# Branch projections as three products of rounded high and low parts, in a one-layer streaming encoder kernel

## The chip, the cores and the metric

The kernel is one launch on one core of a Trainium2 chip. The metric is the device time in microseconds of that core. Times of a kernel are given as the median of several executions; one further execution was taken by the hardware profiler, and all rows of a trace come from that one.

## The reference, cut to what matters

The reference is one layer of a hybrid encoder for 256 prompt tokens, 16 meta tokens in front of them, and 64 sample tokens: an input projection, windowed attention beside a gated linear recurrence, a merge of the two branches, an output projection with a layer norm, and a mixture of 16 experts. The part that the change touches is the merge:

```python
def merge_branches(attn, rnn, gl, w_pa, w_pr, w_o):
    g = jax.nn.sigmoid(gl)
    g_attn, g_rnn = g[..., :D_MODEL], g[..., D_MODEL:]
    return (g_attn * (attn @ w_pa) + g_rnn * (rnn @ w_pr)) @ w_o
```

`attn` has 512 features, `rnn` 1,024, and all widths out are 1,024. `gl` is part of the input projection. 320 tokens go through the merge (256 + 64; the meta tokens are left out there).

## The kernel before

**Weights in units.** All weights of the mixer come through a ring of three slots (`RING = 3`) on SP's DMA queue, as 32 units of 256 output columns with 1,024 input rows, 1 MB each. Units 0 to 2 are query, key and value, 3 to 6 and 8 to 11 the two inputs of the recurrence, 7 its small gates, 12 to 27 the merge, 28 to 31 the output projection. The merge units come in four blocks p = 0, 2, 4, 6 of four units each: the first gate (`ga`), the second gate (`gr_gate`), the attention projection (`pa`, only 512 input rows, so half a unit, loaded by two DMAs), and the recurrent projection (`pr`). A unit holds two channels of 128 output columns. Unit u is loaded into slot u % 3 when unit u - 3 has been consumed, that is, when TensorE's last product of it is done. Unit 31 has a slot of its own, which lies over the first of the buffers named below.

**Split products.** The input projection and the gates are not multiplied in F32. ScalarE casts a unit to `float32r` (`high_of`, line 511) into one of two high buffers, VectorE writes the rest, unit minus high part, as `float32r` into one of three low buffers (`low_of`, line 516), and TensorE forms three products with the same split of the activations: high x high, high x low, low x high (`chan_split`, lines 786 to 788). The list `SPLIT` names the units that are treated so, in order. `high_of` for the nth unit of the list waits until the unit has landed and until unit n - 2 of the list is consumed. The attention and recurrent projections are F32 products straight from the slot (`chan`, line 799), 4 products for each attention channel and 8 for each recurrent one, of 128 x 128 by 320 columns.

**The order around the merge.** Each engine's program is written out by hand. After the last attention step VectorE runs `gelu_cubes(1)`, the low part of unit 13 and `branch(1)` (lines 1478 to 1482), which finishes the recurrent output `rnnT`, then copies the tail of the states (`tail_staged`). ScalarE runs the high part of unit 13 and a tanh over the gelu's input (line 1161). Then, for each block: ScalarE takes each gate channel from PSUM with a tanh (line 1205) and after the four of them makes the high parts of the two gate units of the next block. VectorE multiplies each tanh by its projection (line 1520), makes the low parts in between, and adds the two branches into `merged` (line 1527). TensorE runs ga, gr_gate, pa, pr of a block, two channels each, in that order, and after the last block waits for `merge_made` and starts the output projection (line 950), which it forms for three row tiles and two halves.

PSUM: a ring of four banks `M` in the order of the fills, so a channel's bank is needed again four channels later.

**SP's queue.** From unit 18 on, SP issues a part of an expert's weights (2 MB) behind every second unit: gate, up and down of expert 0, gate and up of expert 1, and down of expert 1 behind unit 29. The slots of the experts lie over the scratch memory of the mixer. The third expert's weights are issued when the output projection is done; afterwards each expert's slot is reloaded when the expert three before it has been read.

Of the kernel before, what the change touches and what calls it, by code (L numbers as in the profile page):

```python
# [7 lines left out]
F32 = mybir.dt.float32  # L8
F32R = mybir.dt.float32r
I32 = mybir.dt.int32  # L10
ALU = mybir.AluOpType
# [4 lines left out]
P = 128  # L16
D = 1024
KD = D // P
SEQ, DEC, META = 256, 64, 16
NTOK = SEQ + DEC  # L20
# [22 lines left out]
TW = TP + GAP + DEC  # L43
# [14 lines left out]
UNIT = KD * 256  # L58
RING = 3
U_QKV, U_XR, U_RG, U_GR, U_MERGE, U_OUT = 0, 3, 7, 8, 12, 28  # L60
NUNIT = 32

SPLIT = [*range(U_RG), *range(U_GR, U_MERGE)] + [u for u in range(U_MERGE, U_OUT) if (u - U_MERGE) % 4 < 2]
SPLIT_AT = ((9, 0), (10, 1), (11, 3))
# [121 lines left out]
CHUNKS = 5  # L186
# [57 lines left out]
def build(nc, t, outs):  # L244
    (y_prompt, y_sample, meta_k, meta_v, win_k, win_v, conv_p, h_p, new_k, new_v, conv_s, h_s) = outs
    with ExitStack() as ctx:
        def sb(name, shape, dt=F32):
            return ctx.enter_context(nc.sbuf_tensor(name, shape, dt))

        def sem(name):  # L250
            return ctx.enter_context(nc.semaphore(name))
# [4 lines left out]

        HALF_Z = KD // 2 * (NALL + META)
        with ExitStack() as under:
# [3 lines left out]
            lower("under_slots", 2 * EXP - HALF_Z, F32)  # L262
            z_low_0 = lower("z_low_0", HALF_Z)
            low_t = lower("weights_low", RING * UNIT)
            high_t = lower("weights_high", 2 * UNIT)
            z_low_1 = lower("z_low_1", HALF_Z)
            lower("under_rest", EXP - (RING + 2) * UNIT - HALF_Z + 3 * D, F32)
            z_high = lower("z_high", 2 * HALF_Z)
        slots = sb("expert_slots", [P, 3 * EXP])
        NWORK = 3 * D + KD * (NALL + META) + 2 * KD * NTOK + 4 * NTOK + 160  # L270
# [27 lines left out]

        scr = Area(slots, 0, 2 * EXP - HALF_Z)

# [7 lines left out]
        kW, kS = scr.take(P), scr.take(P)  # L308
        prob = [scr.take(4, 272), scr.take(4, 272)]
        pT = scr.take(3, 512)  # L310
        xpad = scr.take(KD, XPAD)
        xc = scr.take(KD, TW)
        dec = scr.take(KD, TW)
# [30 lines left out]
        zh = z_high[:, :].rearrange("p (k n) -> p k n", n=NALL + META)  # L344
        rnnT = area.take(KD, NTOK)
        attnT = area.take(4, NTOK)
        merged = area.take(KD, NTOK)
        z1T = rnnT

# [92 lines left out]
        gelu_sq, gelu_cube, gelu_tanh, gelu_done = [sem(f"gelu_{n}") for n in ("sq", "cube", "tanh", "done")]  # L442
        rnn_made = sem("rnn_made")
        tail_staged = sem("tail_staged")
# [56 lines left out]
        def split_order(u):  # L501

            return SPLIT.index(u)

        def high_of(eng, u):

            n = split_order(u)
            unit_loaded(eng, u)
            if n >= 2:
                unit_consumed(eng, SPLIT[n - 2])  # L510
            nc.scalar.copy(high[n % 2], ring[u % RING]).then_inc(high_made, 1)  # L511

        def low_of(eng, u, unit_engine=nc.vector):

            eng.wait_ge(high_made, split_order(u) + 1)
            unit_engine.tensor_tensor(low[u % RING], ring[u % RING], high[split_order(u) % 2], ALU.subtract)\  # L516
                .then_inc(low_made, 1)
# [12 lines left out]
        def _(sp):  # L530
# [69 lines left out]
            for u in range(EARLY, NUNIT):  # L600
                unit(u)
                part, odd = divmod(u - EARLY, 2)
                if not odd and part < 5:
                    expert_part(*divmod(part, 3))
                if u == U_OUT + 1:
                    expert_part(1, 2)
            for u in range(U_OUT, NUNIT):
# [130 lines left out]
        def _(pe):  # L738
# [51 lines left out]

            def chan(u, c, name, rhs, kk):

                unit_loaded(pe, u)
                w = ring[u % RING].rearrange("p (k n) -> p k n", n=256)
                b = M.claim(pe, name)
                o = (c % 2) * P
                n = rhs(0).shape[-1]
                for k in range(kk):
                    mm = nc.tensor.matmul(b[:, 0:n], w[:, k, o:o + P], rhs(k), start=(k == 0), stop=(k == kk - 1))  # L799
                mm.then_inc(M.f_full(name), 1)  # L800
# [97 lines left out]
            for p in range(0, KD, 2):  # L898
                u = U_MERGE + 2 * p
                for m in (p, p + 1):  # L900
                    if m > 0:
                        chan_split(u, m, ("ga", m), META)
                for m in (p, p + 1):
                    chan_split(u + 1, m, ("gr_gate", m), META)
                if p == 0:
                    M.emptied(pe, ("PV", CHUNKS - 1))
                for m in (p, p + 1):
                    chan(u + 2, m, ("pa", m), lambda k: attnT[:, k, :], 4)
                if p == 0:
                    pe.wait_ge(rnn_made, 2)  # L910
                for m in (p, p + 1):
                    chan(u + 3, m, ("pr", m), lambda k: rnnT[:, k, :], KD)

# [151 lines left out]
        def _(act):  # L1065
# [130 lines left out]
            gelu_inner(1)  # L1196

            act.wait_ge(rows_ready, 3)
            for p in range(0, KD, 2):
                for w, name in enumerate(("ga", "gr_gate")):  # L1200
                    for m in (p, p + 1):
                        if m >= 2:
                            act.wait_ge(merge_made, m - 1)
                        b = M.arrived(act, (name, m))
                        run(mtmp[m % 2][w], b[:, 0:NTOK], ACT.Tanh, bias=hbg[:, KD * w + m:KD * w + m + 1], scale=0.5)\
                            .then_inc(M.f_free((name, m)), 1)
                if p < KD - 2:
                    high_of(act, SPLIT[13 + p])
                    high_of(act, SPLIT[14 + p])
            act.wait_ge(merge_made, KD)  # L1210
# [91 lines left out]
        def _(dve):  # L1302
# [200 lines left out]
            gelu_cubes(1)  # L1503
            low_of(dve, SPLIT[12])
            branch(1)

            for k, at in ((0, TP), (1, XPAD - GAP)):
# [6 lines left out]
            dve.wait_ge(yb_out, 16)  # L1514
            for p in range(0, KD, 2):
                for w, (gate, proj) in enumerate((("ga", "pa"), ("gr_gate", "pr"))):
                    for m in (p, p + 1):
                        M.emptied(dve, (gate, m))
                        b = M.arrived(dve, (proj, m))
                        stt(mtmp[m % 2][w], mtmp[m % 2][w], 1.0, b[:, 0:NTOK], ALU.add, ALU.mult)\  # L1520
                            .then_inc(M.f_free((proj, m)), 1)
                    if p < KD - 2:
                        low_of(dve, SPLIT[13 + p + w])
                for m in (p, p + 1):
                    for proj in ("pa", "pr"):
                        M.emptied(dve, (proj, m))
                    tt(merged[:, m, :], mtmp[m % 2][0], mtmp[m % 2][1], ALU.add).then_inc(merge_made, 1)  # L1527
# [211 lines left out]
```

## Time and profile before

| | us |
|---|---|
| median of 3 runs | 654.79 |
| lowest and highest run | 650.2, 655.62 |
| span of the profiled execution | 655.5 |
| TensorE busy in it | 527.6 |
| VectorE busy | 224.4 |
| ScalarE busy | 130.0 |

The span runs from the first to the last instruction of the profiled execution and lies 0.7 us above the median of the runs. The mean granted clock of TensorE over the span is 0.909 of 2.4 GHz. Busy time of TensorE is modelled at its ends, since matmuls overlap; the start times of rows are the safer guide to how fast they follow each other.

### The profile page before, as it was taken

How to read it: one execution, taken by the hardware profiler on the slowest of the kernel's cores; microseconds unless marked ns; L12 is line 12 of the kernel's file. 1: busy time of each engine (PE TensorE's matmuls, PEld its weight loads, DVE VectorE, ACT ScalarE, POOL GpSimd, SP SyncE). 2: the span in 40 equal slices, each digit the busy share in tenths (PEclk: the TensorE clock that was granted, in tenths of full speed). 3: DMA queues.
4: the chain of work that ended last, by engine and by line, in shares of the span. 5: the costliest groups of instructions: out<-in, count | busy, mean ns of one | idle time of the engine just before them, and what ended most of it. 6: DMA issues, size and time to landing. Idle time of an engine off the chain costs nothing.

```text
span 655.5 us, 8986 instructions
## 1 busy us (share of the span) xinstructions
PE 527.6 (80%) x3529; PEld 388.7 (59%) x3530; DVE 224.4 (34%) x472; ACT 130.0 (20%) x240; POOL 71.6 (11%) x86
## 2 busy tenths in 40 slices
PE   1399979999999999999953899996877897788700
PEld 1399955887989788778653555543443453444300
DVE  5624976686432223014444111121011111111047
ACT  1424367843521212000110000000000000000010
POOL 4690300000000000010003400010000000000030
PEclk9999999978999999999955899999788998888855
DMA  7695632402157889870194299999999999999252
GB/s 219 199 247 172 163 113 65 129 1 65 36 189 222 285 283 300 295 253 1 59 379 161 72 379 380 378 387 387 387 387 388 390 388 387 396 397 396 85 169 80
DMA packets 84088, 158.52 MB, mean 242 GB/s; under 512 B 3572, under 2 KB 35792, under 8 KB 84048
## 3 DMA queue, kind: packets, MB, share of 16 engines
q1 hardware_dynamic: 74976, 135.11, 57.9%
q0 software_dynamic: 4784, 13.52, 7.5%
q10 hardware_dynamic: 4288, 9.31, 3.9%
q8 instruction: 30, 0.49, 0.3%
q14 instruction: 10, 0.08, 0.0%
HBM read 146.14 MB, written 11.78 MB: 241 GB/s over the span
## 4 chain that ended last, share of the span: by engine, by line
PE 50%; issue 19%; SPq 12%; DMA 10%; DVE 5%; ACT 2%; POOL 0%; POOLq 0%; DVEq 0%
PE bank L989 8%; PE bank L799 8%; PE bank L950 6%; PE bank L786 6%; PE bank L787 6%; PE bank L788 6%; SPq L576 5%; SPq L580 4%; DMA expert_slots<-in_w_up 4%; DMA expert_slots<-in_w_in 3%; PE bank L875 2%; SPq L575 2%; PE bank L768 1%; PE bank L769 1%; PE bank L855 1%
## 5 line engine op out<-in xcount | busy, mean ns | idle before, releaser
L989 PE MATMUL bank<-expert_slots,work 128*64 128x256 f32 (+3 forms) x1600 | 200.2, 424 | 37.2 <-DMA expert_slots<-in_w_up 17.0
L989 PEld LDWEIGHTS bank<-expert_slots,work 128*64 128x64 f32 (+1 forms) x1600 | 109.2, 141 | 117.1 <-issue 54.8
L786 PE MATMUL bank<-z_high,weights_high 128*128 128x320 f32 (+1 forms) x256 | 81.4, 318 | 0.4 <-DVE weights_low L516 0.4
L787 PE MATMUL bank<-z_low,weights_high 128*128 128x320 f32 (+1 forms) x256 | 80.1, 313 | 0.0
L788 PE MATMUL bank<-z_high,weights_low 128*128 128x320 f32 (+1 forms) x256 | 79.9, 312 | 0.0
L1658 DVE SCALAR_TENSOR_TENSOR work<-work,bank 128x256 f32<-128x256 f32 (+1 forms) x18 | 7.3, 407 | 158.8 <-ACT work L1234 152.9
L516 DVE TENSOR_TENSOR weights_low<-expert_slots,weights_high 128x2048 fp32r<-128x2048 f32 x18 | 41.4, 2299 | 32.9 <-ACT weights_high L511 32.8
L799 PE MATMUL bank<-work,expert_slots 128*128 128x320 f32 x192 | 52.3, 432 | 0.0
L786 PEld LDWEIGHTS bank<-z_high,weights_high 128*128 128x128 f32 x256 | 48.9, 191 | 1.5 <-DVE weights_low L516 0.7
L787 PEld LDWEIGHTS bank<-z_low,weights_high 128*128 128x128 f32 x256 | 48.6, 190 | 0.2
L788 PEld LDWEIGHTS bank<-z_high,weights_low 128*128 128x128 f32 x256 | 48.6, 190 | 0.0
L799 PEld LDWEIGHTS bank<-work,expert_slots 128*128 128x128 f32 x192 | 36.3, 190 | 14.6
L511 ACT CAST weights_high<-expert_slots 128x2048 fp32r<-128x2048 f32 x19 | 36.2, 1906 | 39.6 <-DMA expert_slots<-in_w_in 39.6
L950 PE MATMUL bank<-expert_slots,work 128*128 128x256 f32 (+1 forms) x192 | 42.0, 380 | 1.3 <-DVE work L1527 1.3
L1234 ACT ACTIVATE work<-bank 128x256 f32<-128x256 f32 x16 | 6.1, 384 | 176.5 <-PE bank L989 176.5
L708 POOL DMA_INDIRECT work<-z_rows,index_i x16 | 14.8, 922 | 240.7 <-PE bank L981 169.9
L950 PEld LDWEIGHTS bank<-expert_slots,work 128*128 128x128 f32 (+1 forms) x192 | 32.8, 172 | 10.3 <-DVE work L1527 1.8
L1652 DVE COPY work<-bank 128x384 f32<-128x384 f32 x32 | 16.4, 553 | 47.4 <-PE bank L981 47.4
L1520 DVE SCALAR_TENSOR_TENSOR norm_rows<-norm_rows,bank 128x320 f32<-128x320 f32 x16 | 7.8, 487 | 62.6 <-PE bank L799 62.6
L745 PE MATMUL bank<-const,work 128*128 128x128 f32 (+2 forms) x48 | 8.5, 345 | 25.2 <-DVE work L1325 25.2
L694 POOL DMA_DIRECT2D out<-small x1 | 0.5, 531 | 208.2 <-DVE small L1529 208.2
L745 PEld LDWEIGHTS bank<-const,work 128*128 128x128 f32 (+2 forms) x48 | 6.9, 194 | 26.2 <-DVE work L1325 14.0
(236 smaller groups left out, 573.5 us busy)
## 6 DMA issues: line engine op xcount, KB each, us to landing
expert_slots<-in_w_gate SPq DMA_DIRECT2D x16, 2048.0 KB, 20.9
expert_slots<-in_w_up SPq DMA_DIRECT2D x16, 2048.0 KB, 23.5
expert_slots<-in_w_down SPq DMA_DIRECT2D x16, 2048.0 KB, 21.0
expert_slots<-in_w_in SPq DMA_DIRECT2D x19, 1024.0 KB, 5.5
expert_slots<-in_w_branch_rnn SPq DMA_DIRECT2D x4, 1024.0 KB, 7.9
expert_slots<-in_w_out SPq DMA_DIRECT2D x4, 1024.0 KB, 6.4
expert_rows<-work ACTq DMA_DIRECT2D x32, 128.0 KB, 6.2
expert_rows<-work POOLq DMA_DIRECT2D x16, 128.0 KB, 3.8
```

Of the source, the lines that this page charges most:

```text
L511: nc.scalar.copy(high[n % 2], ring[u % RING]).then_inc(high_made, 1)
L516: unit_engine.tensor_tensor(low[u % RING], ring[u % RING], high[split_order(u) % 2], ALU.subtract)\
L576: sp.dma_start(w_up[s], src[1].rearrange("o (k p) f -> p (o k) f", p=P)).then_inc(u_in[s], 16)
L580: sp.dma_start(w_down[s], src.rearrange("o (k p) f -> p (o k) f", p=P)).then_inc(d_in[s], 16)
L745: mm = nc.tensor.transpose(b[:, k * P:k * P + n], rows[0:n, j, kk * P:kk * P + P], ident[0:n, 0:n])
L786: nc.tensor.matmul(b[:, 0:NALL - lo], wh[:, k, o], zh[:, k, lo:NALL], start=(k == 0), stop=False)
L787: nc.tensor.matmul(b[:, 0:NALL - lo], wh[:, k, o], zl[k // 4][:, k % 4, lo:NALL], start=False, stop=False)
L788: mm = nc.tensor.matmul(b[:, 0:NALL - lo], wl[:, k, o], zh[:, k, lo:NALL], start=False, stop=(k == KD - 1))
L799: mm = nc.tensor.matmul(b[:, 0:n], w[:, k, o:o + P], rhs(k), start=(k == 0), stop=(k == kk - 1))
L950: mm = nc.tensor.matmul(b[0:n, 256 * q:256 * q + 256], merged[:, k, P * j:P * j + n], w[:, k, :], start=(k == 0), stop=(k == KD - 1))
L989: mm = nc.tensor.matmul(bank[m * j:m * j + m, cols], lhsT(k), rhs(k, j), start=(k == 0), stop=(k == kk - 1))
L1652: cp = V.tensor_copy(xT[s][:, 4 * h:4 * h + 4, :], TB[h][:, 0:4 * CAP].rearrange("p (k c) -> p k c", c=CAP))
```

## The change

All 16 merge units are now in `SPLIT`, so the attention and recurrent projections are formed as three `float32r` products too (`project` takes the place of `chan`). The activations are split as well: ScalarE casts the attention output (1,280 columns) and the recurrent output (two halves of 1,280), VectorE subtracts. The attention projection's unit is split over half its length (`unit_size`). In each block ScalarE makes four high parts instead of two: that of `pa` after the two tanh of the first gate, that of `pr` after those of the second, then the next block's two gates; VectorE makes the low parts of `pa` and `pr` ahead of its products of the block. Room for the new parts is made by moving other tiles in scratch memory; `rnnT` moves into the slots and its low part is written in place, and so is that of the attention output. Because the second expert's up and down slots lie over the new tiles, these two parts are now issued behind unit 31. Unit 31 waits for the last recurrent projection, where it waited for the last gate.

```diff
-SPLIT = [*range(U_RG), *range(U_GR, U_MERGE)] + [u for u in range(U_MERGE, U_OUT) if (u - U_MERGE) % 4 < 2]
+SPLIT = [*range(U_RG), *range(U_GR, U_OUT)]
...
+            attn_high = lower("attn_high", HIGH_A)
+            rnn_low = lower("rnn_low", LOW_R)
...
+            rnn_high = lower("rnn_high", KD * NTOK)
+            attn_low = lower("attn_low", 4 * NTOK)
...
+        def unit_size(u):
+
+            return UNIT // 2 if U_MERGE <= u < U_OUT and (u - U_MERGE) % 4 == 2 else UNIT
...
             for u in range(EARLY, NUNIT):
                 unit(u)
                 part, odd = divmod(u - EARLY, 2)
-                if not odd and part < 5:
+                if not odd and part < 4:
                     expert_part(*divmod(part, 3))
-                if u == U_OUT + 1:
-                    expert_part(1, 2)
+            expert_part(1, 1)
+            expert_part(1, 2)
...
-            def chan(u, c, name, rhs, kk):
-
-                unit_loaded(pe, u)
-                w = ring[u % RING].rearrange("p (k n) -> p k n", n=256)
+            def project(u, c, name, rhs_h, rhs_l, kk):
+
+                pe.wait_ge(low_made, split_order(u) + 1)
+                wh, wl = parts(u)
                 b = M.claim(pe, name)
-                o = (c % 2) * P
-                n = rhs(0).shape[-1]
+                o = slice((c % 2) * P, (c % 2) * P + P)
                 for k in range(kk):
-                    mm = nc.tensor.matmul(b[:, 0:n], w[:, k, o:o + P], rhs(k), start=(k == 0), stop=(k == kk - 1))
+                    nc.tensor.matmul(b[:, 0:NTOK], wh[:, k, o], rhs_h[:, k, :], start=(k == 0), stop=False)
+                    nc.tensor.matmul(b[:, 0:NTOK], wh[:, k, o], rhs_l[:, k, :], start=False, stop=False)
+                    mm = nc.tensor.matmul(b[:, 0:NTOK], wl[:, k, o], rhs_h[:, k, :], start=False, stop=(k == kk - 1))
                 mm.then_inc(M.f_full(name), 1)
...
                 if p == 0:
-                    M.emptied(pe, ("PV", CHUNKS - 1))
+                    pe.wait_ge(attn_low_made, 1)
                 for m in (p, p + 1):
-                    chan(u + 2, m, ("pa", m), lambda k: attnT[:, k, :], 4)
+                    project(u + 2, m, ("pa", m), attn_h, attn_l, 4)
                 if p == 0:
-                    pe.wait_ge(rnn_made, 2)
+                    pe.wait_ge(rnn_low_made, 2)
                 for m in (p, p + 1):
-                    chan(u + 3, m, ("pr", m), lambda k: rnnT[:, k, :], KD)
+                    project(u + 3, m, ("pr", m), rnn_h, rnn_l, KD)
...
+            M.emptied(act, ("PV", CHUNKS - 1))
+            nc.scalar.copy(attn_h, attnT).then_inc(attn_high_made, 1)
+            for h in range(2):
+                four = slice(4 * h, 4 * h + 4)
+                act.wait_ge(rnn_made, h + 1)
+                nc.scalar.copy(rnn_h[:, four, :], rnnT[:, four, :]).then_inc(rnn_high_made, 1)
+
             act.wait_ge(rows_ready, 3)
             for p in range(0, KD, 2):
+                n = split_order(U_MERGE + 2 * p)
                 for w, name in enumerate(("ga", "gr_gate")):
...
                             .then_inc(M.f_free((name, m)), 1)
+                    high_of(act, SPLIT[n + 2 + w])
                 if p < KD - 2:
-                    high_of(act, SPLIT[13 + p])
-                    high_of(act, SPLIT[14 + p])
+                    high_of(act, SPLIT[n + 4])
+                    high_of(act, SPLIT[n + 5])
...
             gelu_cubes(1)
             low_of(dve, SPLIT[12])
+            dve.wait_ge(attn_high_made, 1)
+            tt(attn_l, attnT, attn_h, ALU.subtract).then_inc(attn_low_made, 1)
             branch(1)
+            for h in range(2):
+                four = slice(4 * h, 4 * h + 4)
+                dve.wait_ge(rnn_high_made, h + 1)
+                tt(rnn_l[:, four, :], rnnT[:, four, :], rnn_h[:, four, :], ALU.subtract).then_inc(rnn_low_made, 1)
...
             for p in range(0, KD, 2):
+                n = split_order(U_MERGE + 2 * p)
+                low_of(dve, SPLIT[n + 2])
+                low_of(dve, SPLIT[n + 3])
                 for w, (gate, proj) in enumerate((("ga", "pa"), ("gr_gate", "pr"))):
...
                     if p < KD - 2:
-                        low_of(dve, SPLIT[13 + p + w])
+                        low_of(dve, SPLIT[n + 4 + w])
```

## Rows read from the trace of the kernel before

**Rows 1.** The page: the chain that ended last, shares of the span by line.
```profile
PE bank L989 8%; PE bank L799 8%; PE bank L950 6%; PE bank L786 6%; PE bank L787 6%; PE bank L788 6%; SPq L576 5%; SPq L580 4%; DMA expert_slots<-in_w_up 4%; DMA expert_slots<-in_w_in 3%; PE bank L875 2%; SPq L575 2%; PE bank L768 1%; PE bank L769 1%; PE bank L855 1%
```

**Rows 2.** The chain in order of time: start us, us, what.
```profile
186.24 12.92 PE bank L799 x48
...
267.10 12.93 PE bank L799 x48
...
281.48 27.98 PE bank L950 x128
...
372.85 10.56 PE bank L989 x80
```

**Rows 3.** Busy time by stretch, outside the merge (last three: granted clock, DMA share, GB/s).
```profile
300.00:325.00 25.00, 25.00 (x123) 18.39 (x122) 7.60 (x11) 1.37 (x3) 0.00 (x0) 1.00 0.05 22
384.00:416.00 32.00, 29.59 (x344) 18.07 (x342) 5.54 (x14) 2.64 (x7) 1.82 (x2) 1.00 1.03 378
```

**Rows 4.** The same view in the merge (us; busy PE, PEld, DVE, ACT, POOL; clock; DMA).
```profile
200.00:225.00 25.00, 25.00 (x136) 21.52 (x135) 6.43 (x7) 4.01 (x5) 0.00 (x0) 1.00 0.90 296
```

**Rows 5.** ScalarE in order of time, second and third block of the merge.
```profile
206.28 0.53 ACT L1205 ACTIVATE norm_rows<-bank,small 128x320 f32<-128x320 f32 x1 [2.98 <-PE bank L788]
...
213.29 0.53 ACT L1205 ACTIVATE norm_rows<-bank,small 128x320 f32<-128x320 f32 x1 [2.98 <-PE bank L788]
218.55 1.90 ACT L511 CAST weights_high<-expert_slots 128x2048 fp32r<-128x2048 f32 x1 [4.73 <-DMA expert_slots<-in_w_in]
227.22 1.91 ACT L511 CAST weights_high<-expert_slots 128x2048 fp32r<-128x2048 f32 x1 [6.77 <-DMA expert_slots<-in_w_in]
```

**Rows 6.** ScalarE and VectorE in order of time, ahead of the first projection.
```profile
176.62 2.28 DVE L516 TENSOR_TENSOR weights_low<-expert_slots,weights_high 128x2048 fp32r<-128x2048 f32 x1
...
176.74 1.28 ACT L1161 ACTIVATE expert_slots<-expert_slots 128x1280 f32<-128x1280 f32 x1 [3.28 <-DVE expert_slots L1472]
...
178.83 1.49 DVE L1478 SCALAR_TENSOR_TENSOR work<-expert_slots,work 128x1280 f32<-128x1280 f32 x1
...
181.49 0.42 DVE L1482 SCALAR_TENSOR_TENSOR work<-expert_slots,work 128x256 f32<-128x256 f32 x1
```

**Rows 7.** SP's queue in order of time, and a line's time from issue to landing.
```profile
199.26 1.27 SPq L565 DMA_DIRECT2D expert_slots<-in_w_branch_attn  x2
200.57 0.61 SPq L590 DMA_DIRECT2D expert_slots<-in_w_gate  x1
206.21 0.37 SPq L567 DMA_DIRECT2D expert_slots<-in_w_branch_rnn  x1
213.22 0.37 SPq L560 DMA_DIRECT2D expert_slots<-in_w_in  x1
...
217.53 0.37 SPq L560 DMA_DIRECT2D expert_slots<-in_w_in  x1
...
280.05 0.99 SPq L570 DMA_DIRECT2D expert_slots<-in_w_out  x2
...
DMA to landing us min/median/max: 5.1/7.9/8.0
```

**Rows 8.** DMA issues with KB and us to landing: unit 31, and expert parts.
```profile
expert_slots<-in_w_out SPq DMA_DIRECT2D x1, 1024.0 KB, 11.4
...
expert_slots<-in_w_down SPq DMA_DIRECT2D x2, 2048.0 KB, 11.1
```

**Rows 9.** TensorE in order of time, expert stage, after idle time (in brackets).
```profile
449.27 1.08 PE L989 MATMUL bank<-expert_slots,work 128*64 128x256 f32 x8 [3.56 <-DMA expert_slots<-in_w_up]
...
459.90 0.65 PE L989 MATMUL bank<-expert_slots,work 128*64 128x256 f32 x4 [2.49 <-DMA expert_slots<-in_w_gate]
...
485.29 0.69 PE L989 MATMUL bank<-expert_slots,work 128*64 128x256 f32 x2 [3.69 <-DMA expert_slots<-in_w_up]
```

**Rows 10.** Busy time by stretch there (third from the end: granted clock).
```profile
449.00:452.00 3.00, 2.73 (x26) 1.86 (x28) 0.00 (x0) 0.00 (x0) 0.00 (x0) 1.00 1.02 397
...
461.00:464.00 3.00, 3.00 (x18) 2.17 (x16) 0.00 (x0) 0.00 (x0) 0.00 (x0) 0.54 1.04 367
...
485.00:488.00 3.00, 2.71 (x14) 1.57 (x16) 0.00 (x0) 0.00 (x0) 0.00 (x0) 0.52 1.03 402
```

More of the change, by code:

```diff
@@ L257, in build @@
         HALF_Z = KD // 2 * (NALL + META)
+        HIGH_A, LOW_R = 2 * 4 * 272, KD * TW
         with ExitStack() as under:
@@ L260, in lower @@
                 return under.enter_context(nc.sbuf_tensor(name, [P, n], dt))
-            lower("under_slots", 2 * EXP - HALF_Z, F32)
+            lower("under_slots", 2 * EXP - HALF_Z - HIGH_A - LOW_R, F32)
+            attn_high = lower("attn_high", HIGH_A)
+            rnn_low = lower("rnn_low", LOW_R)
             z_low_0 = lower("z_low_0", HALF_Z)
@@ L296, in build @@
         ident, before, ones = cst("ident"), cst("before"), cst("ones")
-        scr = Area(slots, 0, 2 * EXP - HALF_Z)
+        scr = Area(slots, 0, 2 * EXP - HALF_Z - HIGH_A - LOW_R)
+        late = Area(slots, 2 * EXP - HALF_Z - HIGH_A - LOW_R, 2 * EXP - HALF_Z)
         ring_end = 2 * EXP + (RING + 2) * UNIT + HALF_Z
@@ L308, in build @@
         kW, kS = scr.take(P), scr.take(P)
-        prob = [scr.take(4, 272), scr.take(4, 272)]
+        prob = [late.take(4, 272), late.take(4, 272)]
         pT = scr.take(3, 512)
         xpad = scr.take(KD, XPAD)
-        xc = scr.take(KD, TW)
+        xc = late.take(KD, TW)
         dec = scr.take(KD, TW)
@@ L344, in build @@
         zh = z_high[:, :].rearrange("p (k n) -> p k n", n=NALL + META)
-        rnnT = area.take(KD, NTOK)
+        z1T = area.take(KD, NTOK)
         attnT = area.take(4, NTOK)
         merged = area.take(KD, NTOK)
-        z1T = rnnT
+        rnnT = slots[:, 2 * EXP - HALF_Z - LOW_R:2 * EXP - HALF_Z - LOW_R + KD * NTOK].rearrange("p (k n) -> p k n", n=NTOK)
+        rnn_h = rnn_high[:, :].rearrange("p (k n) -> p k n", n=NTOK)
+        rnn_l = rnn_low[:, 0:KD * NTOK].rearrange("p (k n) -> p k n", n=NTOK)
+        attn_h = attn_high[:, 0:4 * NTOK].rearrange("p (k n) -> p k n", n=NTOK)
+        attn_l = attn_low[:, :].rearrange("p (k n) -> p k n", n=NTOK)
         ea = Area(work, 3 * D, NWORK)
@@ L442, in build @@
         gelu_sq, gelu_cube, gelu_tanh, gelu_done = [sem(f"gelu_{n}") for n in ("sq", "cube", "tanh", "done")]
-        rnn_made = sem("rnn_made")
+        rnn_made, rnn_high_made, rnn_low_made = sem("rnn_made"), sem("rnn_high_made"), sem("rnn_low_made")
+        attn_high_made, attn_low_made = sem("attn_high_made"), sem("attn_low_made")
         tail_staged = sem("tail_staged")
@@ L510, in high_of @@
                 unit_consumed(eng, SPLIT[n - 2])
-            nc.scalar.copy(high[n % 2], ring[u % RING]).then_inc(high_made, 1)
+            m = unit_size(u)
+            nc.scalar.copy(high[n % 2][:, 0:m], ring[u % RING][:, 0:m]).then_inc(high_made, 1)
         def low_of(eng, u, unit_engine=nc.vector):
             eng.wait_ge(high_made, split_order(u) + 1)
-            unit_engine.tensor_tensor(low[u % RING], ring[u % RING], high[split_order(u) % 2], ALU.subtract)\
+            m = unit_size(u)
+            unit_engine.tensor_tensor(low[u % RING][:, 0:m], ring[u % RING][:, 0:m], high[split_order(u) % 2][:, 0:m], ALU.subtract)\
                 .then_inc(low_made, 1)
```

## The prediction

> **What bounds the kernel now.** I read the chain that ended last first. It says that the branch projections (line 799) and the three products of the gate projections (lines 786 to 788) are among its largest shares [rows 1]. The chain in order of time shows where: four blocks of line 799, the first from 186.24 and the last from 267.10, each 12.92 us long, so one every 26.95 us; the last ends at 280.03, and 1.45 us later the output projection starts [rows 2]. So TensorE sets the time from 186 to 280 us, and what a block loses or saves there is handed on. Next I asked what happens to it later. In the routed experts the transfers are the limit (DMA share 1.03 in 384 to 416, and the chain runs through SP's issues of expert weights, lines 576 and 580) [rows 1, 3], but these transfers start when an expert's slot has been read, so they are counted from the start of the expert stage and not from zero. Before it, DMA stands idle (share 0.05 in 300 to 325) [rows 3]. I therefore count 1 us saved before 280 as 1 us saved at the end.
>
> In the stage itself TensorE has no idle time and the clock is granted in full, 1.00, while DMA is at 0.90 in the first 25 us [rows 4]. So there are two things to look at besides the matmuls: the chain of cast and subtract (lines 511 and 516) and the transfers of the weight units.
>
> **The matmuls.** A block has 48 records for its 24 products (an F32 product leaves two), so one takes 12.92 / 24 us, or 538 ns [rows 2]. A split channel is 24 matmuls; ScalarE takes the results of three in a row at 206.28 to 213.29, 3.51 us apart, which is 146 ns per matmul [rows 5]. Three of them are 438 ns. A block of 24 products becomes 72 matmuls, 10.5 us; with the gates' 14.02 (four channels) a period is 24.53 us instead of 26.95. Gain 2.42 us a block, 9.7 us in all, if nothing waits. Operands and width are those of lines 786 to 788, so I take their rate as it stands.
>
> The row shows 438 against 538 ns, a ratio of 0.81. The Trainium skill, "FP8 and Floating Point Precision" (TensorE Precision Notes), has a true FP32 product as four passes through the array, of which three products would leave 0.75. By that page the gain would be a quarter of 12.92, 3.2 us a block and 12.9 us in all; the traced rate gives less and is what I use.
>
> **The first block, at 186 us.** ScalarE starts its tanh of the gelu at 176.74 (1.28 us for 1,280 columns), and VectorE is done with the low part of the second gate unit at 178.90 [rows 6]. New on ScalarE: the high part of the attention output, 1,280 columns, priced as that tanh, 177.9 to 179.2. New on VectorE: its low part, 1,280 columns at the 1.1 ns a column of line 516 (2.28 us for 2,048), 1.4 us, 179.2 to 180.7. Only then comes branch(1), three instructions that span 3.1 us [rows 6], so it ends at 183.7 and not 181.9. The first half of the recurrent output is cast while VectorE is busy; the second is cast 183.75 to 185.0. VectorE subtracts both halves, 2 x 1.4 us, to 186.5, and stages the tail (0.4 us) to 186.9. On ScalarE the two tanh for the first gate are queued behind the casts (0.53 us each, to 185.9), then the high part of the attention weight unit, half a unit: about 1.05 us of the 1.90, to 186.9. Low part about 1.2 us: 188.15. TensorE was ready at 186.2: a stall of 2.0 us. Its first pair then takes 3.5 us, to 191.7. Meanwhile: two tanh to 187.8, high of the recurrent weight unit 1.9 to 189.65, low 2.28 to 192.0. Stall 0.35. The block ends at 199.1, against 199.16 before. The first block gains nothing: 2.42 of gain, 2.35 of stalls.
>
> **The other three blocks.** Count from t = 0, where the previous recurrent projection ends. Gates take 7.01 + 7.01 (to 14.02), the attention pair now 3.50 (to 17.53), the recurrent pair 7.01. The attention unit's high and low parts fit under the second gate (7 us for 0.5 + 1.05 + 1.2). The recurrent unit's do not. There are two high buffers, and its own is free only when the second gate has been consumed, at 14.02; in front of it in ScalarE's queue is also the tanh that waits for the same matmuls (0.53). Then 1.90 and 2.28: ready at 18.77, where TensorE wants it at 17.53. Stall 1.24 us.
>
> Its transfer may be later still. It is issued at t + 7.0, behind 2 MB of expert weights; it was so before (199.26, 200.57, 206.21) and landed 8.0 us after its issue, t + 15.0 [rows 7]. The cast then starts at 15.0 and not at 14.5, so the stall is 1.74 us. This holds for two blocks; the last has no expert part ahead of it any more (part 4 moves behind the output units), so it keeps 1.24. Periods: 2 x (24.53 + 1.74) + (24.53 + 1.24) = 78.3 us. From 199.1 this gives 277.4 against 280.03. **Gain 2.6 us.**
>
> The next units still arrive. The following first gate is issued at 14.0 and took 5.3 us, so its high part runs 19.3 to 21.2 and its low part to 23.5, before 26.3. The second gate landed 14.0 us after the first's issue (213.22 to 227.22) [rows 5, 7]: t + 28.0, low part done at 32.3, wanted at 33.3. That is 1 us of margin. If the transfers lose more than that, it becomes the next stall. VectorE's results of the attention pair wait behind the recurrent low part to about 20.2, but their banks are needed again only after 26.
>
> **Moved work.** The two expert parts now issued behind the last output unit (4 MB, each some 11 us to land [rows 8]) land by about 300, into the stretch in which DMA is idle, and are needed after 372 (the second expert's products) [rows 2]. SP waits there for nothing new that matters. The last output unit now waits for the last recurrent projection instead of the gate; but it was issued right behind its predecessor at 280.5 anyway [rows 7]. It landed 11.4 us later, at 291.9 [rows 8]; TensorE wants it after 24 of its products (27.98 us for 64, so 10.5 us) from 281.48, at 292.0 [rows 2]; 2 MB of experts that were queued ahead of it are now behind. That can give 0 to 0.2 us. I put all of this at nothing.
>
> **Sum.** 9.68 (matmuls) - 2.35 (first block) - 1.74 - 1.74 - 1.24 + 0 = 2.6 us. The profiled span is 655.5, so 652.9; on the median of 654.79 this is 652.2.
>
> **Rivals.**
> - *The splits are hidden and the gain is whole.* TensorE runs through, and 9.7 us are saved: 645.1. For it: ScalarE and VectorE are mostly idle in this stage (4.0 and 6.4 us of 25) [rows 4]. Against it: 4.2 us of cast and subtract do not go under 3.5 us of matmuls while the high buffer is held. It would need the casts at half their traced duration. Chance 0.12.
> - *The stalls cost the clock.* In the expert stage TensorE sat idle 2.49 us, and then the granted clock was 0.54 in 461 to 464; after 3.69 us it was 0.52 in 485 to 488; but after 3.56 us (at 449) it stayed at 1.00 [rows 9, 10]. That is the lower of the two levels, 1.2 GHz, for about 3.4 us each time in the granted clock of 3 us stretches, or 1.7 us of lost matmul time. Here four stalls of 1.2 to 2 us stand in otherwise dense work. All four would cost 6.8: 652.2 + 6.8 = 659.0, slower than before by 0.6%. Two are enough to decide the sign: 2.6 saved, 3.4 lost. The Trainium skill, "TensorE: Matmul & The Clock Gate" (HAM oscillation), tells of a kernel whose waits between bursts of matmuls throttled the array again each time; it speaks against this change, and the trace agrees in two of these three places [rows 9, 10]. Chance 0.2 for two or more.
> - *Transfers fall behind.* The period shrinks with the same bytes in it. The first gate's MB lands after 5.3 us and 4 MB after 14.0, so 2.9 us a MB; the 7.5 MB of a period need 21.8 of its 26.3 us. At 3.7 us a MB the gain would be gone; at 4.1, midway to the 5.3 of the lone MB, the two blocks with expert parts take 30.8 us each, 4.5 more: 661.2, and above that it is slower by over 1%. For it: DMA is at 0.9 already [rows 4]. Against it: the delays hardly vary (recurrent unit 7.9 at the median and 8.0 at most) [rows 7]. Chance 0.1.
> - *What I forecast*: stalls eat most of it. Chance 0.58, range of this case 650 to 655.
>
> **Numbers.** A difference of 1% (6.5 us) is about what can be told from none. Faster by over 1% (below 648.2) is the whole gain or most of it: 0.12. Slower by over 1% (above 661.3) is the transfers' case or the clock with something on top: 0.10. Within 1%: 0.78. The range takes in the whole gain and the clock's full price: 645 to 660.
>
> **What would show it.** Right: TensorE idle about 2 us before the first attention projection, released by the low part (line 516), and 1.2 to 1.8 us before each recurrent projection; blocks of 10.5 us plus the stall; the output projection starting near 278.9 and not 281.5; everything later moved by the same amount. Wrong: no idle time at these places (the first rival); a granted clock under 1.00 between 186 and 280 (the second); casts released by a transfer at t + 16 or later (the third). I am most wrong if ScalarE's order around the recurrent cast works out otherwise than its program text says, or if the expert stage does not move with its start.

## The result, and the profile after

| | before | changed |
|---|---|---|
| median of 20 runs, us | 654.14 | 662.76 |
| lowest and highest | 649.14, 658.4 | 653.92, 665.32 |
| span of the profiled execution | 655.5 | 660.2 |
| second gate's start to output projection's start in it | 102.5 | 107.9 |

The ratio of changed to before is 1.0098, 95% interval 1.0069 to 1.0128: about 6.4 us slower. It leaves out slow runs, here five of the changed kernel that lie over 1.5% above its fastest; the medians of all 20 are 8.6 us apart. I had forecast 652.2, in 645 to 660: the time lies outside the range, on the wrong side.

The last row of the table is the stretch that the change touches, from the start of the second gate (unit 13; 178.96 before, 178.73 after) to the start of the output projection (281.48 and 286.63). It carries the difference: +5.4 of the spans' +4.7. What lies behind it took 374.0 us before and 373.6 after, so the experts moved with their start, as assumed. I compare this stretch in all runs below, since executions differ by some us in the parts ahead of it and behind it: over all the traces here the stretch starts at 175.5 to 179.8 us, and what lies behind it takes 370.2 to 376.8.

First TensorE in order of time in the changed kernel: only the instructions that follow idle time of over 0.4 us (in brackets, with the releaser).

```profile
178.73 0.42 PE L803 MATMUL bank<-z_high,weights_high 128*128 128x320 f32 x1 [0.41 <-DVE weights_low L533]
...
185.32 0.61 PE L803 MATMUL bank<-z_high,weights_high 128*128 128x320 f32 x1 [2.81 <-ACT norm_rows L1231]
...
196.60 0.38 PE L815 MATMUL bank<-rnn_high,weights_high 128*128 128x320 f32 x1 [1.26 <-issue]
...
223.55 0.42 PE L815 MATMUL bank<-rnn_high,weights_high 128*128 128x320 f32 x1 [2.13 <-DVE weights_low L533]
...
249.89 0.41 PE L815 MATMUL bank<-rnn_high,weights_high 128*128 128x320 f32 x1 [1.28 <-DVE weights_low L533]
...
265.80 0.41 PE L803 MATMUL bank<-z_high,weights_high 128*128 128x320 f32 x1 [1.59 <-DVE weights_low L533]
...
277.88 0.41 PE L815 MATMUL bank<-rnn_high,weights_high 128*128 128x320 f32 x1 [1.28 <-DVE weights_low L533]
```

The first row is the start of the stretch, as in the kernel before. Where that kernel ran without a gap after 178.96, there are six: four ahead of the recurrent projections (line 815), and two ahead of gate channels (line 803, which was line 786), which I had not forecast. The largest, 2.81 us, stands ahead of the second channel of the second gate, and what released it is ScalarE's tanh, line 1231. ScalarE in order of time at that place, to be held against [rows 6]:

```profile
177.69 1.24 ACT L1217 CAST attn_high<-work 128x1280 fp32r<-128x1280 f32 x1
178.84 1.26 ACT L1221 CAST rnn_high<-expert_slots 128x1280 fp32r<-128x1280 f32 x1
183.49 1.26 ACT L1221 CAST rnn_high<-expert_slots 128x1280 fp32r<-128x1280 f32 x1 [3.39 <-DVE expert_slots L1509]
184.65 0.94 ACT L1231 ACTIVATE norm_rows<-bank,small 128x320 f32<-128x320 f32 x2
185.48 1.05 ACT L527 CAST weights_high<-expert_slots 128x1024 fp32r<-128x1024 f32 x1
```

ScalarE waits 3.39 us for `branch(1)` with the first gate's tanh queued behind the cast. That tanh empties the first gate's bank. The fill list of the four-bank ring runs ga 0, PV 4, ga 1, gr_gate 0, gr_gate 1: the last attention step has a place in it, so the bank that gr_gate 1 needs is that of ga 0. TensorE cannot start it at 182.5, though its operands are all there.

Then the clock. Busy time by stretch, changed kernel (third number from the end of a row: granted clock, as in [rows 4]):

```profile
184.00:188.00 4.00, 2.68 (x10) 2.71 (x11) 3.82 (x7) 2.96 (x5) 0.00 (x0) 0.57 0.02 4
188.00:192.00 4.00, 4.00 (x19) 4.00 (x18) 0.00 (x0) 0.15 (x1) 0.00 (x0) 0.58 0.00 0
```

Some 3.4 us of each row are at 1.2 GHz, the lower of the two levels; 0.8 of these 6.8 us fall into the gap, where TensorE has nothing to do. The channel that starts at 185.32 ends at 191.84 (6.52 us), where a channel takes 3.50. So 3.0 us are lost behind the gap of 2.81.

The unforeseen gap at 265.80 is a transfer's. The chain that ended last has, in order of time:

```profile
248.63 12.85 DMA expert_slots<-in_w_in
261.51 1.92 ACT weights_high L527
263.45 2.30 DVE weights_low L533
```

The fourth block's second gate unit needed 12.9 us from issue to landing; before, it needed 9.7 in the third block [rows 5, 7] and in the fourth.

### The profile page after: what moved, and what is told of

Read it like the earlier page. It is cut to its first block, busy times and chain, and to the rows that moved or that the text cites. A ratio compares the mean times of both kernels' runs of the same rounds, so it can differ in the third digit from the quotient of the medians.

```text
span 660.2 us, 9208 instructions
## 1 busy us (share of the span) xinstructions
PE 519.6 (79%) x3625; PEld 395.3 (60%) x3626; DVE 241.8 (37%) x483; ACT 144.1 (22%) x251; POOL 71.6 (11%) x86
## 4 chain that ended last, share of the span: by engine, by line
PE 55%; issue 22%; DMA 11%; DVE 7%; ACT 4%; SPq 0%; POOLq 0%; DVEq 0%; POOL 0%; ACTq 0%
PE bank L1007 20%; DMA expert_slots<-in_w_in 5%; PE bank L803 5%; PE bank L804 5%; PE bank L805 5%; PE bank L968 5%; PE bank L893 2%; DMA expert_slots<-in_w_out 2%; PE bank L815 2%; PE bank L999 1%; PE bank L817 1%; PE bank L816 1%; PE bank L785 1%; PE bank L786 1%; PE bank L873 1%
## 5 line engine op out<-in xcount | busy, mean ns | idle before, releaser
L1007 PE MATMUL bank<-expert_slots,work 128*64 128x256 f32 (+3 forms) x1600 | 197.5, 422 | 20.8 <-DMA expert_slots<-in_w_up 8.0
L1007 PEld LDWEIGHTS bank<-expert_slots,work 128*64 128x64 f32 (+1 forms) x1600 | 107.7, 140 | 99.6 <-issue 48.8
L533 DVE TENSOR_TENSOR weights_low<-expert_slots,weights_high 128x2048 fp32r<-128x2048 f32 (+1 forms) x26 | 55.4, 2132 | 71.5 <-ACT weights_high L527 71.3
L527 ACT CAST weights_high<-expert_slots 128x2048 fp32r<-128x2048 f32 (+1 forms) x27 | 48.0, 1779 | 40.6 <-DMA expert_slots<-in_w_in 34.9
L968 PEld LDWEIGHTS bank<-expert_slots,work 128*128 128x128 f32 (+1 forms) x192 | 32.8, 172 | 10.4 <-DVE work L1563 1.7
L1030 PE MATMUL bank<-const,work 128*128 128x128 f32 x32 | 7.3, 314 | 23.1 <-issue 23.1
L815 PE MATMUL bank<-rnn_high,weights_high 128*128 128x320 f32 x64 | 20.1, 315 | 6.0 <-DVE weights_low L533 4.7
L1267 ACT COPY work<-bank 128x512 f32<-128x512 f32 x16 | 9.4, 585 | 58.7 <-PE bank L1007 58.7
```

Source lines behind the costliest of these rows:

```text
L527: nc.scalar.copy(high[n % 2][:, 0:m], ring[u % RING][:, 0:m]).then_inc(high_made, 1)
L533: unit_engine.tensor_tensor(low[u % RING][:, 0:m], ring[u % RING][:, 0:m], high[split_order(u) % 2][:, 0:m], ALU.subtract)\
L815: nc.tensor.matmul(b[:, 0:NTOK], wh[:, k, o], rhs_h[:, k, :], start=(k == 0), stop=False)
L968: mm = nc.tensor.matmul(b[0:n, 256 * q:256 * q + 256], merged[:, k, P * j:P * j + n], w[:, k, :], start=(k == 0), stop=(k == KD - 1))
L1007: mm = nc.tensor.matmul(bank[m * j:m * j + m, cols], lhsT(k), rhs(k, j), start=(k == 0), stop=(k == kk - 1))
```

## The experiments

Two theories. A: the first block carries the loss, by the bank, the casts in front of the tanh, and the clock. B: the later blocks carry it, by the high buffers and the transfers. All ratios are to the kernel before on the same chip.

**1. The activations' split alone.** Projections in F32 as before, their weights not split; the casts and subtractions of the activations, with their waits, stay as in the changed kernel (the low parts are written over the high parts, and nothing reads them).

```diff
-                    project(u + 2, m, ("pa", m), attn_h, attn_l, 4)
+                    chan(u + 2, m, ("pa", m), lambda k: attnT[:, k, :], 4)
...
-            tt(attn_l, attnT, attn_h, ALU.subtract).then_inc(attn_low_made, 1)
+            tt(attn_h, attnT, attn_h, ALU.subtract).then_inc(attn_low_made, 1)
```

> The projections stay F32 products and their weights are not split; only the new work on the activations is there (casts of attention and recurrent output on ScalarE, their subtractions on VectorE, with the waits). Theory A, the first block: the casts delay the first gate's tanh, whose bank TensorE wants for the second channel of the second gate; idle time of about 2.8 us before that channel and then some 6.8 us at the lower clock, 5.5 to 6 us lost by 203 us, nothing regained; time 5 to 6 us above the kernel before (ratio 1.008 to 1.009). Theory B, the recurrent units' casts and the transfers in the later blocks carry the loss: this kernel has none of them and is at most 2 us slower (ratio under 1.003).

Measured: 658.41 us, ratio 1.0072 (1.0032 to 1.0112). The gap is there to the hundredth. TensorE in order of time:

```profile
182.12 0.38 PE L803 MATMUL bank<-z_high,weights_high 128*128 128x320 f32 x1 [2.82 <-ACT norm_rows L1230]
...
281.16 0.48 PE L967 MATMUL bank<-expert_slots,work 128*128 128x256 f32 x1 [1.41 <-DVE work L1558]
```

But the clock did not fall in this trace. It is of the fastest of the nine executions (653.22 us):

```profile
182.00:186.00 4.00, 3.88 (x26) 3.83 (x27) 1.40 (x5) 0.91 (x3) 0.00 (x0) 1.00 0.02 4
```

The stretch (175.53 to 281.16) is 105.6 us, 3.1 more than before: the gap, and nothing else. So the gap comes from the work on the activations alone and not from anything in the projections; the fall of the clock behind it is no sure thing. Theory A had expected one. The median execution is 5.2 us longer than the traced one, and the mean granted clock of the traced one is the highest of the nine, 0.924 against 0.909 to 0.917 in the others; whether a fall of the clock makes the difference, no trace shows.

**2. The first gate's tanh ahead of the recurrent casts.**

```diff
             nc.scalar.copy(attn_h, attnT).then_inc(attn_high_made, 1)
+            act.wait_ge(rows_ready, 3)
+            for m in range(2):
+                gate_columns(0, "ga", m)
             for h in range(2):
...
+                        if (w, p) == (0, 0):
+                            continue
```

(`gate_columns` is the wait and the tanh of line 1231. The last two lines leave these two out of the loop over the blocks.)

> The changed kernel with the two tanh of the first gate moved ahead of the casts of the recurrent output, nothing else. Theory A: no idle time before the second gate's second channel and no fall of the clock there; about 2.2 us idle before the first attention projection instead; the first block ends near 198.8 instead of 204.0, so 5 us faster than the changed kernel, level with the kernel before (ratio 0.999 to 1.002). If a gap of 2.2 us also costs the clock, 2 to 3 us of this go again. Theory B: under 1 us is regained.

Measured: 658.45 us, ratio 1.0052 (1.0014 to 1.0089). The gap of 2.81 us is gone; TensorE waits where I had first forecast it, ahead of the first attention projection, and again in the fourth block:

```profile
184.83 0.39 PE L815 MATMUL bank<-attn_high,weights_high 128*128 128x320 f32 x1 [1.80 <-issue]
...
257.85 0.41 PE L803 MATMUL bank<-z_high,weights_high 128*128 128x320 f32 x1 [1.99 <-DVE weights_low L533]
```

The first block lasts 20.0 us from the second gate's start (175.74) to the issue behind its recurrent projection (195.72), against 25.2 in the changed kernel (178.73 to 203.96): 5.2 us back, as theory A has it. That trace has the longest fall of the clock, though. Where the clock fell for only 3.4 us the same block took 23.9 (experiment 3) and 24.0 us (experiment 8), so 4 us back is the safer figure. The stretch is 104.5 and not 102.5, because the gap of 1.99 us brought a fall of the clock of its own (0.64 in 258 to 262), which theory A did not foresee at that place. This kernel is still slower than before: A explains 3.4 of the 5.4 us lost in the stretch, and does not give the gain. The times alone could not tell this, since the interval overlaps that of the changed kernel (1.0069 to 1.0128).

**3. No expert parts among the merge units.**

```diff
-                if not odd and part < 4:
-                    expert_part(*divmod(part, 3))
-            expert_part(1, 1)
-            expert_part(1, 2)
+            for part in range(6):
+                expert_part(*divmod(part, 3))
```

> The changed kernel with all six expert parts issued behind the last output unit, none between the merge units. Theory A: the first block is as in the changed kernel; the later blocks lose their transfer waits (2.13 to about 1.25 before the second recurrent projection, 1.59 before the fourth block's second gate to 0), so 2.5 us faster than the changed kernel (ratio to before about 1.006). The 12 MB land by about 325, before the experts want them. Theory B: the transfers carry most of the loss, 5 us or more come back (ratio at or under 1.002).

Measured: 659.44 us, ratio 1.0063 (1.0025 to 1.0101), as theory A said; the stretch is 103.7 us. The gap of 2.13 became 1.28 and the one of 1.59 is gone. Four gaps of 1.27 to 1.28 us ahead of the recurrent projections stay, the second of them here:

```profile
221.57 0.42 PE L813 MATMUL bank<-rnn_high,weights_high 128*128 128x320 f32 x1 [1.28 <-DVE weights_low L533]
```

So 1.28 us is the gap that the two high buffers leave in a block (experiments 5 and 6 test this), and all above it, and the wait of the gate, goes with the expert parts' transfers. The cost of the clock is smaller here too: 3.4 us at the lower clock around the gap of 2.81 us, where the changed kernel's trace had 6.8. That is why the stretch fell by 4.2 us and not by 2.5.

**4. A third high buffer.** Half a unit long, in scratch memory that is free by then, for the attention units alone; the recurrent unit then takes the first gate's buffer, and its high part is made ahead of the second gate's tanh.

```diff
-            if n >= 2:
-                unit_consumed(eng, SPLIT[n - 2])
+            k = 1 if is_half(u) else 2
+            if len(before_it(u)) >= k:
+                unit_consumed(eng, before_it(u)[-k])
...
-                    high_of(act, SPLIT[n + 2 + w])
+                    if w == 0:
+                        if p == 0:
+                            act.wait_ge(gelu_done, 2)
+                        high_of(act, SPLIT[n + 2])
+                        high_of(act, SPLIT[n + 3])
```

> The changed kernel with a third high buffer of half a unit for the attention projections, so that a recurrent unit's high part waits for the first gate and not for the second; it is made ahead of the second gate's tanh. If the buffer is what holds the recurrent units, the gaps of 1.27, 2.13, 1.29 and 1.29 us before them all go: 6 us faster than the changed kernel. If in the second and third block their transfer (landing at 15 us of the block) holds them too, only the first and the last gap go, and 1.2 to 1.9 us stay in the other two: 2.6 us faster (ratio to before about 1.006).

Measured: 661.31 us, ratio 1.0109 (1.0055 to 1.0163): nothing gained that can be told, where even the modest of the two expectations had 2.6 us. The gaps ahead of the first and last recurrent projection went, those of the second and third are 1.68 and 0.88 us, and the stall moved on to the next unit:

```profile
221.09 0.42 PE L831 MATMUL bank<-rnn_high,weights_high 128*128 128x320 f32 x1 [1.68 <-DVE weights_low L549]
...
236.17 0.42 PE L819 MATMUL bank<-z_high,weights_high 128*128 128x320 f32 x1 [0.75 <-DVE weights_low L549]
...
247.81 0.41 PE L831 MATMUL bank<-rnn_high,weights_high 128*128 128x320 f32 x1 [0.88 <-DVE weights_low L549]
...
264.81 0.43 PE L819 MATMUL bank<-z_high,weights_high 128*128 128x320 f32 x1 [2.66 <-DVE weights_low L549]
```

ScalarE shows what these wait for, the second recurrent unit's transfer first and then the fourth block's second gate:

```profile
216.80 1.91 ACT L543 CAST weights_high<-expert_slots 128x2048 fp32r<-128x2048 f32 x1 [6.32 <-DMA expert_slots<-in_w_branch_rnn]
...
260.53 1.91 ACT L543 CAST weights_high<-expert_slots 128x2048 fp32r<-128x2048 f32 x1 [8.37 <-DMA expert_slots<-in_w_in]
```

The buffer is a cause, but with the expert parts in the queue, freeing it only lets the transfers bind. The unforeseen gap of 2.81 us is still there (186.09), and the clock fell twice, behind it and behind that of 2.66 us.

**5 to 7. The remedies together.** The "order" in all three: the first half of the recurrent output is split in the fifth attention step, where both engines are idle; the first gate's tanh and the attention unit's high part come ahead of the second half's cast, and that unit's low part ahead of the second half's. Experiment 5 adds the late expert parts (3) and the third buffer (4), 6 the late parts alone, 7 the buffer alone.

```diff
+                if c == 4:
+                    act.wait_ge(rnn_made, 1)
+                    nc.scalar.copy(rnn_h[:, 0:4, :], rnnT[:, 0:4, :]).then_inc(rnn_high_made, 1)
             high_of(act, SPLIT[12])
...
+            for m in range(2):
+                gate_columns(0, "ga", m)
+            act.wait_ge(gelu_done, 2)
+            high_of(act, SPLIT[13])
+            act.wait_ge(rnn_made, 2)
+            nc.scalar.copy(rnn_h[:, 4:8, :], rnnT[:, 4:8, :]).then_inc(rnn_high_made, 1)
...
```

(The wait on `gelu_done` is only where the third buffer is. The order alone, without either of the other two, was not run.)

> All three: in the first block the first half of the recurrent output is split early (fifth attention step), the first gate's two tanh and the attention unit's high part come ahead of the cast of the second half; all expert parts behind the last output unit; the third high buffer. If the three waits found so far are all there is, TensorE runs from the second gate (start of the first block) to the output projection without a gap over 0.4 us: 7.01 + 10.5 + 3 x 24.53 + 1.35 = 92.5 us, against 102.5 in the kernel before and 107.9 in the changed one. Ratio to before 0.985. If the next unit's transfer or the order of ScalarE's queue holds it instead, gaps of 1 to 2 us a block come back and it ends near 0.992.

> The same without the third high buffer: the recurrent unit's high part again waits for the second gate. If the buffer is what binds then, gaps of 1.28 us before each of the four recurrent projections and no others: the stretch from the second gate to the output projection is 92.5 + 5.1 = 97.6 us, ratio to before 0.993. If the buffer did not matter: 92.5 us as with it.

> The same with the third high buffer, but the expert parts between the merge units as in the changed kernel. If transfers bind: gaps of 1 to 2 us before the second and third recurrent projection, and of 1 to 3 us before the second gates of the third and fourth block, so 92.5 + 6 = 98.5 us for the stretch, ratio to before 0.994. If they do not: 92.5 us.

| | median, us | ratio (95% interval) | stretch, us | gaps, us |
|---|---|---|---|---|
| 5, all three | 648.05 | 0.9877 (0.9843 to 0.991) | 92.9 | none |
| 6, without the buffer | 656.46 | 0.9982 (0.995 to 1.0014) | 99.3 | 1.37, 1.28, 1.28, 1.28 |
| 7, without the late parts | 650.28 | 0.99 (0.9864 to 0.9935) | 97.4 | 2.30, 1.62 |

Experiment 5 beats both kernels: 1.2% faster than before. Busy time by stretch of it:

```profile
202.00:225.00 23.00, 23.00 (x160) 23.00 (x159) 9.37 (x8) 8.03 (x7) 0.00 (x0) 1.00 0.53 160
225.00:248.00 23.00, 23.00 (x159) 23.00 (x158) 9.13 (x11) 8.56 (x8) 0.00 (x0) 1.00 0.47 145
```

TensorE is never idle in these stretches, the clock is full, and DMA is half idle where it was at 0.90 [rows 4]. The stretch was forecast at 92.5. The ratio was to be 0.985, which lies inside the interval. Taking the buffer away brings back a gap in each block, and nothing else in the stretch, which is 3.2 us shorter than in the kernel before. The time of experiment 6 does not show this, and the ratio of 0.993 forecast for it was not met: its ten executions spread from 648.99 to 658.09 us, and in the one traced, the part behind the stretch took 376.4 us, 2.4 more than before. Why stays open. Taking the late parts away brings back the transfers' waits in the second and third block, though none of the second gate's that I had expected besides:

```profile
214.72 0.41 PE L831 MATMUL bank<-rnn_high,weights_high 128*128 128x320 f32 x1 [2.30 <-DVE weights_low L549]
...
241.19 0.42 PE L831 MATMUL bank<-rnn_high,weights_high 128*128 128x320 f32 x1 [1.62 <-DVE weights_low L549]
```

**8. The changed kernel once more**, unaltered, on the same chip as 5 to 7.

> The changed kernel unaltered, for its time beside the others on one chip and for a second trace. The gaps fall at the same places with the same lengths within 0.1 us (2.81, 1.27, about 2, 1.29, about 1.6, 1.29). If the clock falls whenever TensorE waits 2.81 us, it falls again after that gap and the stretch takes 107.9 us; if it depends on where the gap lies in time, it may stay, and the stretch is then about 105 us. Ratio to before 1.010.

Measured: 663.89 us, ratio 1.0116 (1.0083 to 1.0149). The gap ahead of gr_gate 1 is 2.81 us again. Those of the transfers vary more than expected: 2.74 and 1.79 us ahead of the second and third recurrent projection (2.13 and 1.28 in the first trace), 1.16 ahead of the fourth block's second gate (1.59). The clock fell twice, for some 3.4 us each time, so the first fall was half as long as in the first trace, and the second came in a block where the first trace had none:

```profile
186.33 0.38 PE L803 MATMUL bank<-z_high,weights_high 128*128 128x320 f32 x1 [2.81 <-ACT norm_rows L1231]
...
223.97 0.46 PE L815 MATMUL bank<-rnn_high,weights_high 128*128 128x320 f32 x1 [2.74 <-DVE weights_low L533]
```

```profile
186.00:190.00 4.00, 3.67 (x15) 3.70 (x16) 2.83 (x6) 1.97 (x4) 0.00 (x0) 0.58 0.01 4
224.00:228.00 4.00, 4.00 (x17) 4.00 (x18) 3.01 (x3) 0.88 (x1) 0.00 (x0) 0.57 1.05 402
```

The stretch is 108.7 us.

**One ledger for all.** With 92.9 us as the stretch without a gap, the gaps' sum, what the clock costs (half of the time in which TensorE works at the lower level; 3.0 for the first row, measured above) and about 0.27 us more for each gap account for every kernel with split projections within 0.3 us. The 0.27 is the rest of the first row, (107.9 - 92.9 - 10.4 - 3.0) / 6; the other rows test it. The rows around a gap show where it comes from, here in the changed kernel:

```profile
221.12 0.30 PE L817 MATMUL bank<-attn_high,weights_low 128*128 128x320 f32 x1
223.55 0.42 PE L815 MATMUL bank<-rnn_high,weights_high 128*128 128x320 f32 x1 [2.13 <-DVE weights_low L533]
223.80 0.31 PE L816 MATMUL bank<-rnn_low,weights_high 128*128 128x320 f32 x1
```

In the dense stream one of these matmuls starts 0.15 us after the other, while its record lasts 0.3. A gap is counted from the end of the last record, so 0.16 us of the wait are not in it, and the second matmul behind it starts 0.25 us after the first, 0.10 more than usual. From 221.12 to 223.80 it is 2.68 us where 0.29 would do: 2.39 lost, at a gap of 2.13.

| kernel | gaps: sum (count) | lower clock costs | 92.9 + all | measured |
|---|---|---|---|---|
| changed | 10.4 (6) | 3.0 | 107.9 | 107.9 |
| changed, again | 11.1 (6) | 3.4 | 109.0 | 108.7 |
| tanh first | 8.2 (5) | 1.7 | 104.2 | 104.5 |
| parts late | 7.9 (5) | 1.6 | 103.7 | 103.7 |
| third buffer | 8.8 (5) | 3.4 | 106.4 | 106.1 |
| 6, without the buffer | 5.2 (4) | 0 | 99.2 | 99.3 |
| 7, without the late parts | 3.9 (2) | 0 | 97.3 | 97.4 |

## Why the prediction was wrong

- **The bound, and that it is handed on**: right. 5.4 us lost in the stretch, 4.7 in the span.
- **How far off, and where**: I had the stretch 2.6 us shorter, and it is 5.4 longer, so 8.0 us are missing. Of these 5.0 lie in the first block (0.1 us of gain forecast, 4.9 of loss measured, from the second gate's start to the block's end), and 3.0 in the other three (82.7 us from there to the output projection, and 79.7 forecast). In the second trace (experiment 8) they are 3.8 and 5.0. So the unforeseen gap is the largest single error, and not the only one.
- **The matmuls, 9.7 us**: right. With all gaps away the stretch is 92.9 against 102.5: 9.6 us. The gain is there in the changed kernel too, and is spent: 9.6 less gaps of 10.4, 3.0 for the clock and 1.6 for what a gap costs beyond its length is the 5.4 lost.
- **The first block, 2.35 us of stalls**: this is the step that failed. The casts and the tanh were timed well: second recurrent cast at 183.75 forecast and 183.49 measured, tanh at about 185.0 and 184.65. What failed is the sentence "TensorE was ready at 186.2". TensorE was waiting from 182.5 for that very tanh. I had taken the bank of the second gate's second channel as free, by the pattern of the other blocks, where a channel's bank is wanted again four channels later (my description of the kernel before says so for all); in the first block the last attention step has a place in the fill list and the distance is shorter. That made a stall of 2.81 us at another place, 3.0 us of lower clock behind it, and then 1.26 instead of 0.35 ahead of the recurrent projection, since without a stall at the attention projection nothing covers that unit's cast. The block, forecast level with before, ended 4.7 us later (203.96 and not 199.26) and took 4.9 more. Experiments 1 and 2 show it: the split of the activations alone gives the gap, the tanh moved ahead takes it away.
- **1.24 us a block from the two high buffers**: right. Where no transfer is late the gap is 1.27 to 1.37 us (experiments 3 and 6), and it goes with the third buffer (5).
- **1.74 us for the transfer of the recurrent unit in two blocks**: right in kind. It was 2.13 and 1.28 us in one trace, 2.74 and 1.79 in the other: 3.4 to 4.5 in sum against 3.5.
- **"The next units still arrive", 1 us of margin**: wrong. The fourth block's second gate landed after 12.9 us and not 9.7, and TensorE waited 1.59 us. I had taken the delay of a transfer from the kernel before. The changed kernel asks for this unit 3.5 us after the first gate's, where it was 4.3, with the same expert part in between. Experiment 3 takes this wait away, so it is the expert part's; that the sooner request is what made it longer is my reading, and not shown.
- **The sum of stalls**: I took a stall at its bare length. Each costs about 0.27 us more, 1.6 us over six. And I put the clock at nothing in the sum, where it cost 3.0 and 3.4 us in the two traces.
- **The rivals**: the clock's was the right mechanism. I gave it 0.2 and 1.7 us for each fall, four falls at most; one gap of 2.81 us brought a fall in four traces of five, and cost 1.6 to 3.0 us. It did not act alone, though: without the unforeseen gap there would have been nothing as long for it to act on in the first block (behind the 1.80 us of experiment 2 it did not fall). By the Trainium skill, "TensorE: Matmul & The Clock Gate" (HAM oscillation), waits between bursts of matmuls throttle the array again. The traces agree for some waits, of 1.99 to 2.81 us, and not for others, given below. The rival of transfers falling behind was right for the fourth block and was priced for all of them.

The range ended at 660 because I let the clock's rival stand only on my own stalls, and had no case in which a stall was longer than forecast or stood elsewhere.

## What to carry to other kernels

When work is put into an engine's queue, list everything that stands behind it in that queue and what each of these frees, PSUM banks in the order of the fill list included; the pattern of the steady state need not hold for the first round. A resource that is taken away as a bound (here a buffer) is worth nothing while another (here the transfers) is as late: in this kernel the order gave back 4 to 5.2 us of its block, the buffer alone nothing that could be told in the time, and all three remedies together 15.0 us of the stretch (107.9 to 92.9). Delays of transfers read from the kernel before need not hold when the requests come sooner.

## What the runs showed of the hardware

The granted clock did not follow the length of a wait alone. Behind TensorE's idle time of 2.81 us it fell in four traces out of five: for 6.8 us in one, for 3.4 us in three, and not at all in experiment 1. It fell behind 2.74, 2.66 and 1.99 us, and not behind 2.30, 2.13, 1.88, 1.80 or 1.79. In the expert stage of the kernel before it fell behind 1.94 us too (at 467.20; 0.54 in 468 to 469, then 0.50). What decides among gaps of one length was not tried.

A split product (three `float32r` matmuls of 128 x 128 by 320 columns) takes 438 ns and an F32 one 538. Over the whole stretch that made 9.6 us, close to the 9.7 worked out from the rows of the kernel before. By the Trainium skill, "FP8 and Floating Point Precision" (TensorE Precision Notes), a true FP32 product is four passes through the array; three of four would have made an estimated 12.9 us, and the runs show less.
